# bf16 copies of the channel mixer weights in DRAM, stores at first use, and a new order

## What was changed

Every channel mixer block that is loaded as f32 for the first time (`gu`, `dn` of the first channel mixer, `gx`, `dx` of tile 0 of the second) is stored as bf16; `gx`, `dx` of tile 3 of the first, and all later blocks of the second channel mixer are loaded from the copies by SyncE's queue. All stores stand in SyncE's program at the first use of their block, where those of the mixer weights stood at the last use of the slot's block before. The load of tile 3's inputs stands 8 steps later, the step `const` is cut in two, and three steps get a later earliest time in the planner; with new seeds the order is another one.

```diff
-    return block[0] in ("gu", "dn", "xw", "gx", "dx") or block[1] == 0
+    k = block[0]
+    if k in ("gu", "dn"):
+        return block[1] == 1
+    if k in ("gx", "dx"):
+        return block[1] == 2 and block[3] == 0
+    return k == "xw" or k not in EARLY and block[1] == 0
+
+def kept(block):
+    return from_f32(block) and block[0] != "xw"
+
+def copies_of(block):
+    k = block[0]
+    if k in ("gu", "dn") or k in ("gx", "dx") and block[1:4:2] == (2, 1):
+        return [("gx", 2, block[2], 0)] if k in ("gu", "gx") else [x for x in LOADS if x[0] == "dx" and x[1] == 2 and x[3] == 0]
+    if k == "gx":
+        return [("gu", 1, block[2])]
+    if k == "dx":
+        return [x for x in LOADS if x[:2] == ("dn", 1)]
+    return [] if k in EARLY else [(k, 0, block[2])]
...
+    gub_d = {f: nc.dram_tensor(f"gub{f}", [ND, 128, 2048], BF16).ap() for f in (1, 2)}
+    dnb_d = {f: nc.dram_tensor(f"dnb{f}", [4, 128, 256 * ND], BF16).ap() for f in (1, 2)}
...
         for s in ORDER:
+            for block in STORE_AT.get(s, ()):
+                slot, _wide, copy = places_of(block)
+                sp.wait_ge(*landed(block))
+                e.dma_start(out=copy, in_=slot).then_inc(slot_kept[PLACE[block] % NRING], 16)
             for block in LOAD_AFTER.get(s, ()):
                 if not from_f32(block):
-                    b, n = MB[block[0], block[2]]
-                    kept = (block[0], 0, block[2])
-                    sp.wait_ge(slot_kept[PLACE[kept] % NRING], 16 * KEPT[kept])
-                    ring_load(sp, e, block, ring[PLACE[block] % NRING][:, 0:n], wb_d[b][:, 0:n])
-            for block in LOAD_AFTER.get(s, ()):
-                if block in KEPT:
-                    b, n = MB[block[0], block[2]]
-                    sp.wait_ge(*landed(block))
-                    e.dma_start(out=wb_d[b][:, 0:n], in_=ring[PLACE[block] % NRING][:, 0:n]).then_inc(slot_kept[PLACE[block] % NRING], 16)
+                    for slot, count in copies_in(block):
+                        sp.wait_ge(slot_kept[slot], 16 * count)
...
+                    ring_load(sp, e, block)
...
-            if s == ("nm", "u", 1, 7):
-                sp.wait_ge(*after("o", s))
+            if s == X3_AT:
+                sp.wait_ge(*after("o", ("nm", "u", 1, 7)))
...
+STORE_AHEAD = 0
+X3_AT = ORDER[AT_POSITION["nm", "u", 1, 7] + 8]
...
 for _i, _b in enumerate(LOADS):
-    if _b[:1] + _b[2:] in MB and _b[1] == 0:
+    if kept(_b):
         KEPT[_b] = 1 + sum(PLACE[_x] % NRING == _i % NRING for _x in KEPT)
+        _at = _first[_b] - STORE_AHEAD
+        if _i >= NRING:
+            _at = max(_at, AT_POSITION[_last[LOADS[_i - NRING]]])
+        STORE_AT.setdefault(ORDER[max(_at, 0)], []).append(_b)
```

More of the change, by code:

```diff
@@ L108, in side_steps @@
     rope = [[[("rope", t)], [("rope1", t)], [("rope2", t)]] for t in range(NT)]
-    o = [[("const",)], [], *rope[0], *rope[1]]
+    o = [[("const", 0)], [("const", 1)], [], *rope[0], *rope[1]]
     o += [[("mq", i), ("mq", i + 1)] for i in (0, 2)] + [[("mo",)], [], [("mn",)], []]
-    o += [[("mk", h), ("mk", h + 1)] for h in (0, 2)] + [[("mv", a, b) for b in range(2)] for a in range(2)]
+    o += [[("mk", h), ("mk", h + 1)] for h in (0, 2)] + [[("mv", a, b) for a in range(2) for b in range(2)]]
     o += [x for c in range(8) for x in ([x3[c]], [])[:1 + c % 2]]
@@ L205, in cost @@
     return 0
-OPS = {"xa": "cS", "xr": "le", "xn": "L", "gu": "sL", "gw": "LsLL", "gx": "tLL", "dn": "L", "dx": "L", "sq": "cL", "on": "le", "nm": "L", "const": "L" * 14,
+OPS = {"xa": "cS", "xr": "le", "xn": "L", "gu": "sL", "gw": "LsLL", "gx": "tLL", "dn": "L", "dx": "L", "sq": "cL", "on": "le", "nm": "L", "const": "M" * 8,
        "rope": "M" * 7, "rope1": "M" * 5, "rope2": "nS", "mq": "c", "mo": "le", "mn": "M" * 8, "mk": "c", "mv": "c",
@@ L383, in begin @@
         t = max(t, ARRIVAL.get(s[:3], 0.0))
+        if s in (("on", "u", 3), ("on", "z", 0), ("on", "z", 1)):
+            t = max(t, self.ready.get(needs(s)[0], NEVER) + 3.0)
         if s in DELAY:
@@ L462 @@
 SEGMENT = 40
-SEEDS = (0, 812, 0, 433, 157, 950, 727, 214, 0, 649, 881, 961, 568, 0,
-          0, 0, 0, 0, 231, 0, 0, 0, 0, 0, 0, 0, 0, 0, 0, 0, 0, 283, 163, 446, 527, 0, 794, 659, 0)
+SEEDS = (0, 717, 0, 594, 959, 191, 223, 649, 0, 236, 881, 961,
+         898, 397, 615, 0, 0, 0, 260, 161, 552, 0, 0, 0, 0, 0, 394, 159, 0, 0, 0, 283, 163, 446, 173, 667, 794, 351, 0)
 WAIT_SHARE = 0.6
@@ L559, in finishes @@
     if k == "const":
-        return {"dve": tuple(f"c{i}" for i in range(20))}
+        return {"dve": tuple(f"c{i}" for i in (range(8), range(8, 15))[step[1]])}
     if k == "rope":
@@ L738, in blocks @@
     return []
+EARLY = ()
 def from_f32(block):
-    return block[0] in ("gu", "dn", "xw", "gx", "dx") or block[1] == 0
+    k = block[0]
[15 more added lines that the diff above has]
+    return [] if k in EARLY else [(k, 0, block[2])]
 PLAN = plan()
@@ L883, in build_program @@
     slot_in = {q: [semaphore(f"{q}_slot_in{i}") for i in range(NRING)] for q in ("pool", "sp")}
+    early_in = semaphore("early_in")
     slot_kept = [semaphore(f"slot_kept{i}") for i in range(NRING)]
@@ L1672, in step @@
                     n += 1
+                if s[1]:
+                    n = 8
+                    step(ts(hv[:, 0:24], vecs[:, V_GB:V_GB + 24], 0.5, None, ALU.mult))
+                    step(ts(hv[:, 24:25], vcol(V_ON), 0.5, None, ALU.mult))
+                    step(ts(hv[:, 25:27], vecs[:, V_BA:V_BA + 2], -1.0, None, ALU.mult))
+                    for i in range(2):
+                        for o in range(2):
+                            step(e.memset(qz[i][64 - 64 * o:128 - 64 * o, o, :], 0.0))
+                    continue
                 w32, part = X[4][:, 0:256], half(X[5][:], 0)[:, 0:256]
@@ L1684, in vector @@
                         step(ts(wa2[:], part, vcol(V_SEL), None, ALU.mult))
[L1685 to L1692, removed]
             elif k in ("rope", "rope1"):
@@ L1912, in vector, with places_of, ring_load @@
                 scaled(dst, dst, V_FIN + c, X[4 + h][:, 0:256]).then_inc(DVE, 1)
-    def ring_load(lane, e, block, out, source):
+    def places_of(block):
+        k = block[0]
+        slot = ring[PLACE[block] % NRING]
+        if k in ("gu", "gx"):
+            f, j = block[1:3]
+            return slot[:], gu_d[f][j], gub_d[f][j]
+        if k == "xw":
+            return slot[:], xw_d[block[1]], None
+        if k == "dx":
+            f, part, _t, q = block[1:]
+            base, ns = WIDE[part]
+            return slot[:, 0:256 * ns], *(d[f][q, :, base * 256:(base + ns) * 256] for d in (dn_d, dnb_d))
+        if k == "dn":
+            f, part, half_ = block[1:]
+            base, ns = PARTS[part]
+            return slot[:, 0:512 * ns].rearrange("p (q n) -> p q n", q=2), *(
+                d[f][2 * half_:2 * half_ + 2, :, base * 256:(base + ns) * 256].rearrange("q p n -> p q n") for d in (dn_d, dnb_d))
+        b, n = MB[k, block[2]]
+        return slot[:, 0:n], wm_d[b][:, 0:n], wb_d[b][:, 0:n]
+    def ring_load(lane, e, block):
+        out, wide, copy = places_of(block)
         n = PLACE[block]
@@ L1921, in ring_load @@
                 lane.wait_ge(slot_kept[n % NRING], 16 * KEPT[LOADS[n - NRING]])
-        e.dma_start(out=out, in_=source).then_inc(slot_in["pool" if from_f32(block) else "sp"][n % NRING], 16)
+        e.dma_start(out=out, in_=wide if from_f32(block) else copy).then_inc(slot_in["pool" if from_f32(block) else "sp"][n % NRING], 16)
+    early = sorted(EARLY_COLUMNS)
     def sync(sp, e):
@@ L1943, in sync @@
         for s in ORDER:
+            for block in STORE_AT.get(s, ()):
+                slot, _wide, copy = places_of(block)
+                sp.wait_ge(*landed(block))
+                e.dma_start(out=copy, in_=slot).then_inc(slot_kept[PLACE[block] % NRING], 16)
             for block in LOAD_AFTER.get(s, ()):
                 if not from_f32(block):
-                    b, n = MB[block[0], block[2]]
-                    kept = (block[0], 0, block[2])
-                    sp.wait_ge(slot_kept[PLACE[kept] % NRING], 16 * KEPT[kept])
-                    ring_load(sp, e, block, ring[PLACE[block] % NRING][:, 0:n], wb_d[b][:, 0:n])
-            for block in LOAD_AFTER.get(s, ()):
-                if block in KEPT:
-                    b, n = MB[block[0], block[2]]
-                    sp.wait_ge(*landed(block))
-                    e.dma_start(out=wb_d[b][:, 0:n], in_=ring[PLACE[block] % NRING][:, 0:n]).then_inc(slot_kept[PLACE[block] % NRING], 16)
+                    for slot, count in copies_in(block):
+                        sp.wait_ge(slot_kept[slot], 16 * count)
+                    if block[0] in EARLY and block[1] == 0:
+                        sp.wait_ge(early_in, 16 * len(early))
+                    ring_load(sp, e, block)
             if s == ("xn", 1, 7):
@@ L1958, in sync @@
                 e.dma_start(out=X[4][:, 0:256], in_=wa2_d).then_inc(wa2_in, 16)
-            if s == ("const",):
```

(33 more changed lines are left out.)

## What the kernel has to compute

```python
h = h + 0.5 * _swiglu(_rmsnorm(h, ffn1_norm[l]), ffn1_wg[l], ffn1_wu[l], ffn1_wd[l])
h = h + _mixer(h, mem, positions, mix_norm[l], mem_norm[l], w_in[l], ...)
h = h + 0.5 * _swiglu(_rmsnorm(h, ffn2_norm[l]), ffn2_wg[l], ffn2_wu[l], ffn2_wd[l])
return _rmsnorm(h, final_norm)
```

## The kernel as it stood

| | us |
|---|---|
| median of 3 runs | 1737.76 |
| lowest, highest | 1735.11, 1973.36 |
| the profiled execution's own time | 1731.19 |
| its span (slowest core) | 1730.2 |
| TensorE busy in the span | 1614.1 (93%) |
| queue 0, converting (127.35 MB) | 44.5% of the DMA engines' time |
| queue 1, plain (97.18 MB) | 17.6% of the DMA engines' time |

### One profiled run, no edit

The page is one execution under the profiler, slowest core; times in us unless marked ns, Lnnn a source line. Parts: engine busy times, 40 slices in busy tenths (PEclk is TensorE's granted clock), DMA queues, the critical chain, the costliest instruction groups (busy, mean ns, idle before and its releaser), DMA issues.

```text
span 1730.2 us, 25658 instructions; the slowest of 8 cores (1721.5 to 1730.2 us)
## 1 busy us (share of the span) xinstructions
PE 1614.1 (93%) x7498; PEld 733.1 (42%) x7648; DVE 943.4 (55%) x1608; ACT 723.8 (42%) x1177; POOL 162.4 (9%) x295
## 2 busy tenths in 40 slices
PE   6899999997799987899999989999999989999996
PEld 2344544443344433344444444444444434444443
DVE  3766337665475534864446765444755544543346
ACT  4212121145355522668623557742478862211113
POOL 0000000001112111101002011001100000010000
PEclk9999999998899999999999999999999999999999
DMA  9454643339989999765459677557953366455433
GB/s 207 71 84 80 98 95 70 62 88 204 205 146 178 178 206 201 168 128 119 104 166 200 149 146 198 92 134 171 217 104 56 92 181 159 75 93 82 76 49 98
DMA packets 76070, 226.18 MB, mean 131 GB/s; under 512 B 8608, under 2 KB 12960, under 8 KB 75936
## 3 DMA queue, kind: packets, MB, share of 16 engines
q0 software_dynamic: 42112, 127.35, 44.5%
q1 hardware_dynamic: 33824, 97.18, 17.6%
HBM read 293.38 MB, written 35.39 MB: 190 GB/s over the span
## 4 chain that ended last, share of the span: by engine, by line
PE 79%; DMA 8%; issue 4%; DVE 4%; ACT 3%; DVEq 0%; POOL 0%; another core or an unknown queue 0%; ACTq 0%; SPq 0%; POOLq 0%
PE ps_all L1092 30%; PE ps_all L1065 22%; PE ps_all L1102 10%; PE ps_all L1112 6%; DMA ring<-wm 5%; PE ps_all L1200 3%; PE ps_all L1187 3%; PE ps_all L1208 2%; DMA hS<-x 1%; DMA wb<-ring 1%; DVE oa L1566 1%; DVE hS L1569 1%; ACT L1325 1%; DVE X L1566 1%; DMA ring<-f2g 0%
## 5 line engine op out<-in xcount | busy, mean ns | idle before, releaser
L1065 PE MATMUL ps_all<-nt,ring 128*128 128x512 bf16 x1320 | 315.7, 383 | 13.9 <-DMA ring<-wm 11.7
L1092 PE MATMUL ps_all<-nt,ring 128*128 128x512 bf16 x1377 | 309.5, 379 | 4.3 <-DMA ring<-f2g 1.7
L1092 PE MATMUL ps_all<-B,ring 128*128 128x512 bf16 x1250 | 285.5, 383 | 8.8 <-DMA ring<-f1g 3.8
L1569 DVE SCALAR_TENSOR_TENSOR hS<-ps_all,hS 128x512 f32<-128x512 f32 (+1 forms) x312 | 204.4, 675 | 54.7 <-PE ps_all L1102 16.4
L1358 ACT ACTIVATE F<-ps_all 128x512 f32<-128x512 f32 x102 | 60.6, 595 | 381.1 <-PE ps_all L1092 360.3
L1092 PEld LDWEIGHTS ps_all<-nt,ring 128*128 128x128 bf16 x1408 | 137.2, 98 | 168.1 <-issue 5.0
L1065 PEld LDWEIGHTS ps_all<-nt,ring 128*128 128x128 bf16 x1344 | 132.1, 99 | 172.1 <-issue 21.4
L1092 PEld LDWEIGHTS ps_all<-B,ring 128*128 128x128 bf16 x1280 | 125.4, 98 | 162.1 <-issue 16.7
L1102 PE MATMUL ps_all<-oa,ring 128*128 128x512 bf16 x835 | 186.3, 379 | 5.6 <-DVE oa L1566 4.8
L1566 DVE TENSOR_TENSOR oa<-F,ps_all 128x512 bf16<-128x512 f32 x102 | 70.0, 687 | 207.0 <-PE ps_all L1092 181.9
L1468 ACT ACTIVATE P<-ps_all 128x512 bf16<-128x512 f32 (+1 forms) x288 | 148.4, 577 | 47.5 <-PE ps_all L1187 46.4
(11 more groups left out here) (210 smaller groups left out, 1611.9 us busy)
## 6 DMA issues: line engine op xcount, KB each, us to landing
ring<-wb SPq DMA_DIRECT2D x84, 512.0 KB, 5.0
ring<-f2g POOLq DMA_DIRECT2D x66, 512.0 KB, 7.4
ring<-f1g POOLq DMA_DIRECT2D x44, 512.0 KB, 7.9
ring<-wm POOLq DMA_DIRECT2D x28, 512.0 KB, 10.7
wb<-ring SPq DMA_DIRECT2D x28, 512.0 KB, 9.5
ring<-f2d POOLq DMA_DIRECT2D x28, 384.0 KB, 6.4
ring<-wb SPq DMA_DIRECT2D x36, 256.0 KB, 3.9
outT<-hS SPq DMA_DIRECT2D x16, 512.0 KB, 3.4
```

The lines of the kernel that those rows point to most:

```text
L1065: i = e.matmul(out, lhsT=w[:, k, col:col + 128], rhs=source(k), start=k == 0, stop=k == nk - 1)
L1092: i = e.matmul(ps(s, name), lhsT=w[:, o + c, :], rhs=source, start=c == 0, stop=c == 7)
L1569: return e.scalar_tensor_tensor(out=out, in0=in0, scalar=scalar, in1=in1, op0=op0, op1=op1)
```

## Timing with the edit

Run time went up by 2.2%.

| | us | against before, 95% interval |
|---|---|---|
| before | 1736.43 median of 4 runs | |
| changed | 1773.48 median of 4 runs (1770.86 to 1972.57) | 1.0225 [1.0191, 1.0259] |
| profiled execution of the changed kernel | span 1772.5 | |

By the medians the change made the kernel 37 us slower; by the ratio, 39 us. It is slower clear of noise; whether by more than 2% the interval leaves open.

What follows compares the result with a forecast made beforehand. The prediction took TensorE to bound the kernel nearly everywhere except two stretches of the mixer's first tile, 400 to 500 and 600 to 700 us. Its terms, 13 + 3 + 5 - 3 = 18 us, gave 1719 us, range 1694 to 1743.

Steps and rivals of the forecast that it cites:

- 3 us for stores in the first channel mixer: First channel mixer, where TensorE waits little: storing the bf16 copies was taken to cost 3 us.
- The converting queue's relief: 400 to 500 us: f1g and f1d loads move to the plain queue, returning 13 us of idle and 3 us of clock loss.
- The merge of tile 0: 600 to 700 us, chain of loads and slot stores: 5 us back from fewer f1 transfers and the new order.
- The strongest way to the other side: Mixer stage: slots held by stores, 0.7 us per kept block, some 70 blocks, cost 50 us; about 1770 us.

## Review

### Why the prediction was wrong

The prediction was 1719 us, in a range of 1694 to 1743; the kernel took 1773.48 us, 1.0225 [1.0191, 1.0259] of before.

**The main cause is the new order of steps.** It makes the kernel slower under each of three data paths: by 2.9% with channel mixer weights loaded as f32 each time (1.0286 against 1), by 2.5% with bf16 copies of the first channel mixer's weights alone (1.0196 against 0.9944), and by 1.4% with all copies (1.0225 against 1.0085): 50, 44 and 24 us. The prediction treated the order as a small gain, a part of the 5 us that it took back "from fewer f1 transfers and the new order" (f1 is the first channel mixer), and gave it no price and no chance of its own. That is the first step that failed.

**A second step failed with it: the sum had no price for the second channel mixer's copies.** It charged 3 us for stores in the first channel mixer and said of the second one's only that its weights of tile 0 "gain stores". With the order of before and the whole new data path the kernel took 1751.20 us, 1.0085 of before; that too is above the predicted range. The kernel with the same order and the first mixer's copies alone took 0.9944; the 24 us between the two are the price of the second mixer's copies.

**How the order costs it.** The channel mixer blocks of other tiles are filling for the mixer's chain of short dependent steps, and the new order spends them too early. While tile 2 went from its first projection to its last gate, the kernel before ran 113 filling matmuls among 268 in 60 us, with TensorE busy 59.24 us at a clock of 1.00. The changed kernel had 28 left among 206, and needed 56 us, with TensorE busy 47.98 us at a clock of 0.90. When the planner was told to keep four blocks, 64 matmuls, for that stage, and planned the rest anew, the kernel took 1.0088 [1.0069, 1.0106] of the time before instead of 1.0225: 24 of 39 us. Some 6 us of these arise in the stage itself. By an estimate of what TensorE loses to idle time and to its clock (the stretch less its busy time times its granted clock, in steps of 50 us, median of the eight cores), the new order loses 25 us from 1000 to 1200 us, where the old one loses 9 with any copies, and with the four blocks kept it loses 8. Which differences of the order planned anew bring this is open, and so is what the new order loses earlier: from 700 to 1000 us it loses 21 us with the first mixer's copies alone, where the old one loses 5. The Trainium skill, Perfetto Trace Analysis, section Optimization Strategy, says that where the most contended engine changes over time, interleaving the regimes may help. This trace agrees from the other side: with little left to interleave, TensorE was idle for 8 of 56 us.

**The converting queue's relief was real, and smaller than predicted.** The prediction took 20 us of transfer out of 400 to 500 us and 13 + 3 us of time from that. The queues' time there fell from 96.4 to 80.0 us, 16 us; TensorE's busy time rose by 4.4 us and its clock from 0.90 to 0.98 on the slowest cores, by 2.5 us in the medians of all cores. The step that was too large is the one from transfer time to waits: of the 18 us of idle in the kernel before, 13.2 us were waits for mixer weights, which come converted as before, and 2.4 us waits for the blocks that moved. Here the transfer time that left the stretch came back only in part: with the old order and copies of the first channel mixer's weights alone TensorE still waited 10.2 us for mixer weights, and the time that it lost in the stretch, by the same estimate, fell from 22 to 15 us, by 7 where the prediction had 16. That kernel took 1724.27 us, 0.9944 [0.9926, 0.9962] of before: 10 us are what the first mixer's copies were worth, where the prediction had 18 for the whole change.

**The merge of tile 0 gave nothing.** The prediction took 5 us back in 600 to 700 us. The chain there is still one of converted loads (12 to 16 us) and stores of their slots (7 to 12 us), and busy time was 79.34 us, 79.35 before, at a clock of 0.90 instead of 0.99. With the old order and the first mixer's copies alone that stretch gave nothing either (24 us lost before and after, by the same estimate). The new order had also used up the filling from tile 3 by 628 us, where it lasted until 695 us before.

**The strongest way to the other side named the right time, about 1770 us, and a mechanism that is real but not the main one.** It said that slots held by stores would cost 50 us and undo the gain. That the time came out near its number is luck, since the order, which it didn't name, brought at least 24 of the 39 us. With the old order the stores and copies of the second channel mixer's weights cost 1.4%, 24 us (1.0085 against 0.9944): loads and stores stand in one program of SyncE, so four stores followed each other, 38 us of store time from 931 to 972 us, and the load that TensorE needed came last. With the new order the same copies cost some 5 us (1.0225 against 1.0196, intervals overlapping): the stretch from 700 to 1000 us, where they cost most with the old order, has lost that time to the new order already. The detail was wrong as well: with every store issued earlier, where the slot's load is issued, the kernel took 1808.13 us, 1.0406 of before, for the loads behind each store then waited for the landing of its block. The Trainium skill, Perfetto Trace Analysis, section DMA Optimizations, advises that inputs and outputs may go to different issuing engines. The four stores in a row agree in so far as one program for both cost time here; a kernel with the stores on another engine was not tried.

**What that sums to:** first copies 10 us gained; the order, on top of them, 44 us lost; the second mixer's copies, on top of both, 5 us lost: 39 us, the measured 1.0225 by construction. Taken the other way round, the second copies first, the two losses are 24 and 24 us. The order is the larger part or an equal one on either path.

### What to carry to other kernels

A change of a kernel's order is a change of its own: run the new data path with the old order and the new order with the old path before either is judged, and expect that the two losses don't add up. Before transfer time is counted as time saved, look at which transfers the waits are for. Work that fills the gaps of a dependent chain is a stock; look at how much of it is left where the chain is barest, not only at how busy TensorE is where it is spent. Where an engine's program issues both loads and the stores that free their slots, a store that stands behind a waiting load is late, and a load that stands behind a store waits for that store's block; both cost time here.

### What the runs showed of the hardware

How long a transfer took to land went with the stretch that it stood in. Over the changed kernel's page, plain loads of 512 KB landed sooner than plain stores of the same size (engine, count, size and median us from issue to landing):

```profile
ring<-gub SPq DMA_DIRECT2D x66, 512.0 KB, 3.7
gub<-ring SPq DMA_DIRECT2D x44, 512.0 KB, 9.3
```

They stand in stages of different load. From 400 to 500 us of the same kernel, where loads and stores ran side by side, the order was the other way round:

```profile
ring<-gub SPq DMA_DIRECT2D x10, 512.0 KB, 7.6
...
wb<-ring SPq DMA_DIRECT2D x5, 512.0 KB, 6.4
```

So the 9.3 us are no rate of a store; they are what a slot paid for being kept in this kernel.

The prices per MB that the prediction used held after the change. From 400 to 500 us the converting queue took 5.9 us of the DMA engines' time per MB before (79.2 us for 13.53 MB) and 5.5 after (33.1 us for 6.01 MB), the plain queue 3.0 (17.2 us for 5.71 MB) and 3.2 (46.9 us for 14.60 MB). The first queue also carries transfers that aren't weights.
